# Neighbourhood attention in a three-layer kernel: weights transposed unnormalised, sums' reciprocals spread over partitions by TensorE

## The edit

The exponentials are no longer multiplied by the reciprocal. The raw ones are transposed and multiplied by the values, and the result is multiplied afterwards. Since that result has channels in partitions and queries in the free dimension, the reciprocals (one per query, a column of 128 partitions) must be spread: PE multiplies the identity by the column, broadcast to 64 columns, which gives 64 rows that each hold the 128 reciprocals. The diff:

```diff
-    s4 = lambda u, j: sm[:, 128 + (u % 4) * 4 + j:129 + (u % 4) * 4 + j]
+    s4 = lambda u, j: sm[:, 128 + (u % 8) * 4 + j:129 + (u % 8) * 4 + j]
+    na_st = sm[:, 128:160].rearrange("p (u j) -> p u j", u=8)
+    s4_two = lambda i, j: na_st[:, 2 * i % 8:2 * i % 8 + 2, j:j + 1]
...
     def dve_na_max(e, i):
...
-            if u >= 4:
-                e.wait_ge(s["na_p"], 2 * u - 6)
+            if u >= 8:
+                e.wait_ge(s["na_p"], i - 3)
...
     def dve_na_norm(e, i):
-        for u in (2 * i, 2 * i + 1):
-            e.wait_ge(s["na_e"], u + 1)
-            e.reciprocal(s4(u, 3), s4(u, 2)).then_inc(s["na_p"], 1)
-            e.wait_ge(s["na_p"], 2 * u + 1)
-            e.tensor_scalar(na_pb(u), na_pb(u), s4(u, 3), None, ALU.mult).then_inc(s["na_p"], 1)
+        e.wait_ge(s["na_e"], 2 * i + 2)
+        if i >= 4:
+            e.wait_ge(s["na_o"], i - 3)
+        e.reciprocal(s4_two(i, 3), s4_two(i, 2)).then_inc(s["na_p"], 1)
 
     def pe_na_t(e, i):
...
-            e.wait_ge(s["na_p"], 2 * u + 2)
+            e.wait_ge(s["na_e"], u + 1)
...
     def pe_na_o(e, i):
...
-            e.wait_ge(s["na_u"], hp)
-        pe_idle(e, (0, 0, 0, 0, 0, 2, 0, 0)[i])
+            e.wait_ge(s["na_u"], 2 * hp)
...
+        e.wait_ge(s["na_p"], i + 1)
+        for u in (2 * i, 2 * i + 1):
+            p0 = 64 * (u % 2)
+            k = mm(e, bank[5][p0:p0 + 64, 256 + t * 128:256 + (t + 1) * 128], s4(u, 3).broadcast_to([128, 64]),
+                   c_("ident"), True, True, True)
         k.then_inc(s["na_o"], 1)
 
+    def act_na_o(e, hp):
+        e.wait_ge(s["na_o"], 2 * hp + 2)
+        e.activation(uc(hp), bank[5][:, 0:256], ACT.Copy).then_inc(s["na_u"], 1)
+
     def dve_na_o(e, hp):
-        e.wait_ge(s["na_o"], 2 * hp + 2)
-        e.tensor_copy(uc(hp), bank[5][:, 0:256]).then_inc(s["na_u"], 1)
+        e.wait_ge(s["na_u"], 2 * hp + 1)
+        e.tensor_tensor(uc(hp), uc(hp), bank[5][:, 256:512], ALU.mult).then_inc(s["na_u"], 1)
...
+            if i >= 4 and i % 2 == 0:
+                act_na_o(e, (i - 4) // 2)
```

More of the change, by code:

```diff
@@ L1460, in pe_na_o @@
                 p0, h = 64 * (u % 2), 2 * hp + u % 2
-                k = mm(e, bank[5][p0:p0 + 64, t * 128:(t + 1) * 128], V[:, j * 512 + h * 64:j * 512 + h * 64 + 64],
-                       na_pt(u)[:, j * 128:(j + 1) * 128], j == 0, j == 3)
+                mm(e, bank[5][p0:p0 + 64, t * 128:(t + 1) * 128], V[:, j * 512 + h * 64:j * 512 + h * 64 + 64],
+                   na_pt(u)[:, j * 128:(j + 1) * 128], j == 0, j == 3)
+        e.wait_ge(s["na_p"], i + 1)
[3 more added lines that the diff above has]
+                   c_("ident"), True, True, True)
         k.then_inc(s["na_o"], 1)
+    def act_na_o(e, hp):
+        e.wait_ge(s["na_o"], 2 * hp + 2)
+        e.activation(uc(hp), bank[5][:, 0:256], ACT.Copy).then_inc(s["na_u"], 1)
     def dve_na_o(e, hp):
-        e.wait_ge(s["na_o"], 2 * hp + 2)
-        e.tensor_copy(uc(hp), bank[5][:, 0:256]).then_inc(s["na_u"], 1)
+        e.wait_ge(s["na_u"], 2 * hp + 1)
+        e.tensor_tensor(uc(hp), uc(hp), bank[5][:, 256:512], ALU.mult).then_inc(s["na_u"], 1)
     aff = sm[:, 128:160]
@@ L2163, in pe_program @@
         pe_proj(e, 47, **XN)
-        e.wait_ge(s["na_u"], 4)
+        e.wait_ge(s["na_u"], 8)
         pe_router(e, range(0, 4))
@@ L2418, in act_program @@
         for c in range(4):
-            e.wait_ge(s["na_u"], c + 1)
+            e.wait_ge(s["na_u"], 2 * c + 2)
             act_split_u(e, 20 + c, c, gc)
```

## What the kernel has to compute

```python
s_nb = jnp.einsum('bqhd,bkhd->bhqk', qb, kb).astype(jnp.float32) * scale + bias
s_nb = jnp.where(mask, s_nb, NEG_INF)
s_cx = jnp.einsum('bqhd,bkhd->bhqk', qb, k_ctx).astype(jnp.float32) * scale
p = jax.nn.softmax(jnp.concatenate([s_nb, s_cx], axis=-1), axis=-1).astype(v.dtype)
return (jnp.einsum('bhqk,bkhd->bqhd', p[..., :nk], vb)
        + jnp.einsum('bhqk,bkhd->bqhd', p[..., nk:], v_ctx))
```

## Baseline

| | |
|---|---|
| runs, us | 1364.77, 1366.18, 1367.3 |
| profiled execution, its own time | 1364.16 us |
| its span | 1362.3 us |
| PE, DVE, ACT, POOL busy | 76%, 35%, 21%, 3% |
| granted TensorE clock, mean | 0.87 |
| moved by DMA | 486.96 MB, 357 GB/s over the span |

### Its profile

The page is one execution under the profiler, slowest core; times in us unless marked ns, Lnnn a source line. Parts: engine busy times, 40 slices in busy tenths (PEclk is TensorE's granted clock), DMA queues, the critical chain, the costliest instruction groups (busy, mean ns, idle before and its releaser), DMA issues.

```text
span 1362.3 us, 16778 instructions
## 1 busy us (share of the span) xinstructions
PE 1041.2 (76%) x7282; PEld 618.8 (45%) x7282; DVE 476.8 (35%) x895; ACT 283.4 (21%) x502; POOL 36.3 (3%) x69
## 2 busy tenths in 40 slices
PE   8999999999999986484675756666485675747577
PEld 7977986799978732131231313213131231313223
DVE  5977877887896311011010101101011010101113
ACT  6536665754265200000000000000000000000002
POOL 0001100000000000000000000000000000000000
PEclk9999999999999998787778878787777777868789
DMA  9755168344436999999999999999999999999996
GB/s 382 273 207 210 69 262 366 129 155 186 186 124 276 405 427 439 431 433 432 431 432 433 432 431 431 435 432 431 432 434 432 431 431 433 432 433 431 432 422 276
DMA packets 21137, 486.96 MB, mean 357 GB/s; under 512 B 2535, under 2 KB 3080, under 8 KB 4936
## 3 DMA queue, kind: packets, MB, share of 16 engines
q1 hardware_dynamic: 20200, 484.31, 84.3%
q10 hardware_dynamic: 864, 1.57, 0.3%
HBM read 484.83 MB, written 1.05 MB: 357 GB/s over the span
## 4 chain that ended last, share of the span: by engine, by line
PE 48%; DMA 42%; DVE 7%; issue 1%; ACT 1%; another core or an unknown queue 0%; DVEq 0%; SPq 0%; ACTq 0%
PE ps L281 46%; DMA places<-in_experts 42%; DVE xT L1800 2%; DVE R L1768 1%; DVE R L1764 1%; DVE ring_r L335 1%; PE ps L1440 0%; PE ps L1812 0%; DMA ring<-in_pieces 0%; DVE hT_r L526 0%; DVE hT L509 0%; DVE hT_r L518 0%; DVE ring_r L349 0%; PE ps L1085 0%
## 5 line engine op out<-in xcount | busy, mean ns | idle before, releaser
L281 PE MATMUL ps<-places,R 128*32 128x512 f32 (+2 forms) x3168 | 448.1, 725 | 277.2 <-DMA places<-in_experts 275.1
L281 PEld LDWEIGHTS ps<-places,R 128*32 128x32 f32 x3168 | 110.1, 132 | 596.1 <-DMA places<-in_experts 316.7
L1761 DVE SCALAR_TENSOR_TENSOR R<-R,ps 128x512 f32<-128x512 f32 x16 | 11.0, 687 | 306.7 <-ACT R L1756 306.7
L281 PE MATMUL ps<-hT_r,ring_r 128*128 128x256 f32 x400 | 113.1, 283 | 0.0
L281 PE MATMUL ps<-U_r,ring_r 128*128 128x256 f32 x480 | 107.7, 284 | 0.4 <-DVE hT_r L526 0.3
L335 DVE TENSOR_TENSOR ring_r<-ring,ring_r 128x2048 fp32r<-128x2048 f32 (+1 forms) x44 | 98.7, 2275 | 24.6 <-ACT ring_r L329 24.6
L1764 DVE SCALAR_TENSOR_TENSOR R<-R,ps 128x512 f32<-128x512 f32 x16 | 11.0, 688 | 227.3 <-PE ps L281 227.3
L281 PE MATMUL ps<-late_r,ring_r 128*128 128x256 f32 x448 | 84.5, 287 | 0.9 <-DVE U_r L538 0.7
L329 ACT ACTIVATE ring_r<-ring 128x2048 fp32r<-128x2048 f32 (+1 forms) x44 | 81.5, 1895 | 7.0 <-DMA ring<-in_pieces 6.9
L281 PEld LDWEIGHTS ps<-U_r,ring_r 128*128 128x128 f32 x480 | 82.2, 192 | 1.2 <-DVE hT_r L526 1.0
L1756 ACT ACTIVATE R<-ps 128x512 f32<-128x512 f32 x16 | 9.6, 597 | 325.4 <-PE ps L281 325.4
(11 more groups left out here) (365 smaller groups left out, 1080.1 us busy)
## 6 DMA issues: line engine op xcount, KB each, us to landing
places<-in_experts SPq DMA_DIRECT2D x54, 6144.0 KB, 49.6
places<-in_experts SPq DMA_DIRECT2D x29, 2048.0 KB, 18.1
ring<-in_pieces SPq DMA_DIRECT2D x20, 2048.0 KB, 8.6
ring<-in_wmodt SPq DMA_DIRECT2D x8, 2048.0 KB, 8.8
ring<-in_wmodk SPq DMA_DIRECT2D x4, 2048.0 KB, 9.3
ring<-in_pieces SPq DMA_DIRECT2D x2, 1024.0 KB, 8.0
places<-in_experts SPq DMA_DIRECT2D x2, 1024.0 KB, 34.4
ring<-in_pieces SPq DMA_DIRECT2D x1, 1792.0 KB, 12.4
```

What stands on the lines that cost most here:

```text
L281: mm = lambda e, o, l, r, st, sp_=True, sk=False: e.matmul(o, l, r, start=st, stop=sp_, skip_group_check=sk)
L1761: e.scalar_tensor_tensor(h, h, 1.0, bank[2 * (ex % 2)][:, :], ALU.add, ALU.mult).then_inc(s["me_h2"], 1)
```

## Forecast, written ahead of the run

It took PE's arrival at the experts, which the weight stream waits for, as the bound. Turn 6's scores 1.26 us later plus five pairs, 1.29, taken as 2.5, gave 1368.7 us (+0.18%), range 1366.0 to 1371.0.

## Measured

New time over old: 1.0013, so close to no change.

The changed kernel takes 1368.01 us (median of 20 runs, 1365.88 to 1370.39) against 1366.36 us before (20 runs on the same chip): a ratio of 1.0013, with a 95% interval of 1.0007 to 1.0018. That is 1.7 us, or 0.9 to 2.5 us, and it is a loss. The forecast was a loss of 2.5 us, reckoned from a median of 1366.18 us.

What follows compares the result with a forecast made beforehand.

Steps and rivals of the forecast that it cites:

- What rules the time: Before the experts: PE's arrival rules, a microsecond there is one of the whole; piece 2 about 1.0 us behind as second bound.
- The sum that ended at 469.1: Experts' weight stream: 419.1 + 1 for the first byte + 49 for ten pieces, just when piece 12 is issued.
- DVE's relief: Attention loop: DVE is relieved of 11.2 us, of which only a 0.1 us PE wait before turn 6's scores counts.
- The pair: Two more PE matmuls behind each of eight value-product blocks: 0.257 us each, 2.06 us in all (1.0 to 3.7).
- the rival of 0.46 us: On PE, a pair's two matmuls don't overlap or weight loads aren't hidden: 0.46 us a pair, +4.0 us, 1370.2; chance 0.16.
- The filler: Two unread matmuls removed before turn 8's value products; PE waits for ACT's copy until the same moment: worth 0.
- The copy in two steps: Turn 4, ACT copies bank 5 behind exponentials, then DVE multiplies: PE's wait before turn 6's scores 0.59 us, not 0.10.
- Other waits: PE's value products of the next head pair wait for DVE's product; 0.8 us of slack left, so costs 0.
- The sum: Turn 6's scores move 1.26 us, five pairs behind add 1.29: PE leaves the loop 2.55 later, taken as 2.5.
- the forecast's case: The main case, 2.5 us slower through PE's path, given chance 0.65; a third of it over 2.7 us.
- Bank 5 as the bound: ACT's copy comes too late, PE stands before value products of turns 5, 7, 9: +4.0 us, 1370.2; chance 0.07.
- DVE's relief reaching PE: DVE is the true source of PE's waits in the loop, and they go: 1365.5 to 1366.6 us; chance 0.12.

Runs made afterwards that it cites:

- pairs_twice: The changed kernel with every pair of spreading matmuls issued twice, eight pairs more; 1.0026 times the kernel before.
- piece2_late: The changed kernel with SP's piece 2 of the experts' weights waiting for the end of the Hyena branch; 1374.38 us, 1.0063 times the kernel before.
- relief_only: The kernel before without the 16 products of exponentials by reciprocals, nothing added, output not normalised; 0.9999 times the kernel before.
- pairs_only: The kernel before, normalising as it did, with the eight pairs of spreading matmuls added and their result unused; 1.0004 times the kernel before.
- no_filler: The kernel before without the two matmuls in turn 8 that nobody reads; one run, 91.11 us from first Hyena transposes to piece 12's issue, against 91.12.
- copy_first: The changed kernel with ACT's copy of bank 5 ahead of its turn's exponentials instead of behind them; 1.0003 times the kernel before.
- dve_both: The changed kernel without ACT's copy: DVE copies bank 5 and multiplies in place; 1.0005 times the kernel before.

## Review

### Why the prediction was right, point by point

- **What rules the time.** PE's arrival at the experts ruled, and the time agrees with a microsecond of the whole for each on that path: +1.94 on the path and +1.7 (0.9 to 2.5) in time, +3.48 and +3.6 (2.2 to 5.1) for pairs_twice. That the stream waits for PE is shown by its dry windows, and the other bound, piece 2, by piece2_late. The 1 us for the first byte in the working was an assumption that no row gave. The window 422 to 426 after moves 266 GB/s, at 430 as much as 2.5 us of its four, so the first bytes of piece 2, issued at 422.02, come about 1.5 us behind it (an estimate). The sum that ended at 469.1 was so exact by luck; the dry windows carry the argument.
- **DVE's relief.** Counted at nothing beyond the 0.10 us wait; measured 0.16, by relief_only. Shown. The 0.10 was read off the end of the transform's row, 3.62 us behind its start; what follows can start 3.55 behind it, so the wait was 0.17.
- **The pair.** This is the term that was mis-sized: 0.257 us was reckoned and 0.22 measured, in three kernels (after, pairs_only, pairs_twice), so 1.76 us for eight and not 2.06. Two matmuls at different halves of the output partitions do overlap with one identity read by both; the rival of 0.46 us falls. My 0.257 was an eighth of a block's full length for each matmul, and that length holds a tail of about 0.1 us towards the transposes, which one more pair doesn't repeat: in the rows after, the eight value matmuls pass to the pair in 0.93 us, and the pair to the transposes in 0.32.
- **The filler.** Worth 0, measured -0.01 us by no_filler. Shown.
- **The copy in two steps.** The step was the wait before turn 6's scores, 0.59 forecast instead of 0.10. The profile marks 0.51; counted from the start of the transform, as the 0.17 of before is, it is 4.13 - 3.55 = 0.58. DVE waited 2.36 us for ACT where "some 2 us" was forecast, and copy_first and dve_both took the wait away. Each link came nearly as reckoned: from the exponentials to DVE's product 404.45 - 402.70 = 1.75 us (reckoned 1.77), from L1354 to the maxima 410.41 - 404.87 = 5.54 (5.56), from the maxima to the scores 1.64 (1.64). The whole is 9.35 us instead of 9.47, mostly since the reciprocal and L1354 overlap by 0.08.
- **Other waits.** Counted 0. The short wait at the projection between turns 9 and 10, 0.19 us, took up most of one pair; it was left out of the sum. The copies of turns 6, 8 and 10 cost PE nothing that shows, as forecast: from the scores of turn 6 to the value products of turn 10 the distance between the changed kernel and copy_first stays at 0.58 to 0.56 us.
- **The sum.** Forecast 2.5 us; the parts as measured are 1.76 for the pairs, -0.17 and -0.19 for the waits that took them up, and 0.57 for the detour of the copy (after against copy_first), in all 1.97, and the path says 1.94. Piece 2 was forecast 2.3 later and is 2.0 later. In the forecast's own terms: the scores of turn 6 moved by 1.06 us and not 1.26, since the two pairs before them and the chain were each a little shorter (0.43 instead of 0.51, 9.35 instead of 9.47), and what stands behind them added 0.88 and not 1.29: five pairs at 0.22, less the 0.19. Every error made the forecast too high, so none hid another. In the chances, a third of the forecast's case is said to lie over 2.7 us, and 0.28 is used; with a third, slower would have been 0.45 and not 0.41.
- **The other rivals.** Bank 5 as the bound: no wait of PE for L1476 stands in the trace after; in turn 4 the product ended at 404.87, and PE's value products came at 405.75. DVE's relief reaching PE: -0.16 us, not -1.7.

What stays open: the 1.7 us of time and the 1.94 us of the path agree within the interval, but the interval is too wide to say whether the last 0.2 us are lost again in the stream. Nor do the times say whether the detour's 0.57 us on the path is 0.57 us of the whole: in time the step from after to copy_first and dve_both looks larger, and that from before to pairs_only smaller than the path has them.

### What to carry to other kernels

Find the one engine whose arrival starts the stream that bounds the rest, and price each edit by what it adds to that engine's path; ten microseconds taken off another engine were worth 0.16 us of that path here. Where work must be added on that engine, put it into the waits that the timeline shows (here 0.81, 0.58 and 0.74 us): six of eight pairs became free that way. And when one step is split over two engines, look at what the first engine does just before it: the same copy behind two exponentials cost 0.57 us on PE's path, and ahead of them nothing.

### What the runs showed of the hardware

A pair of float32 matmuls of K = 128, 64 output partitions each in different halves, and 128 columns took 0.21 to 0.23 us net behind others of its kind, even with weights broadcast from a single column of SBUF and the same moving identity; one full-width matmul of 128 columns took as much, 0.23, at the same granted clock of 1.00. DVE's product L1431 took 1.52 us instead of about 0.49 where it ran beside POOL's product (389.32). POOL's timeline before:

```profile
389.30 1.27 POOL L1304 TENSOR_TENSOR G<-G 128x512 f32<-128x512 f32 x1 [2.12 <-DVE G L1298]
```

After the change another instruction meets POOL's last product. DVE's timeline after:

```profile
422.42 1.26 DVE L1376 TENSOR_SCALAR U<-R 128x256 f32<-128x256 f32 x1
...
424.05 0.29 DVE L1376 TENSOR_SCALAR U<-R 128x256 f32<-128x256 f32 x1
```

The same instruction on 256 columns takes 1.26 us and 0.29 us. POOL's product beside the first of them:

```profile
422.07 1.46 POOL L1304 TENSOR_TENSOR G<-G 128x512 f32<-128x512 f32 x1 [1.19 <-DVE G L1298]
```

It ends at 423.53, and the slow L1376 at 423.68. That one waits for the other is my reading of the two times; no run here took POOL's product away. But taking L1431 out did not end the slow instruction: in relief_only, where L1431 is all that DVE has less to do, L1376 takes 1.24 us beside POOL's product, and in the kernel before, where L1431 met it, 0.29.
